# Gelu output's two parts in pairs of 2304 bytes, mixer A's in rows of 1280, conv states kept in place

## Chip, cores and metric

The kernel runs on one core of a Trainium2 chip. The metric is the device time in microseconds. TensorE is called PE, VectorE DVE, ScalarE ACT, GpSimd POOL and the engine that issues most transfers SP. 

## What is computed

One inference step of a decoder layer, for a prompt of 256 positions and for 8 samples of one position each; both share the weights, so the kernel treats 264 columns ("tokens", TOK = 264) at once. D_MODEL is 2048, D_FF 5632.

```python
h = rms_norm(x, g_pre_mix);  qA,kA,vA,qB,kB,vB = split(h @ w_in)         # 2048 -> 4352
oA = sliding-window attention with sinks (qA, kA, vA)                     # 1024
oB = dilated sliding-window attention (qB, kB, vB)                        # 1024
x = x + rms_norm(concat(rms_norm(oA), rms_norm(oB)) @ w_out, g_post_mix)  # 2048 -> 2048
h = rms_norm(x, g_pre_ffn);  u = h @ w_gate;  up = h @ w_up               # 2048 -> 5632 each
c = conv_b + sum(conv_w[j] * u_pad[:, j:j + L] for j in range(3))
y = (gelu(c) * up) @ w_down                                               # 5632 -> 2048
x = x + rms_norm(y, g_post_ffn)
```

Besides x, the kernel returns keys and values of both mixers and the conv states: the last two rows of u of the prompt (2 columns per channel), and for each sample the two last rows of its padded u (16 columns per channel), where the first rows come from the input state_conv.

## The kernel before

Everything is float32. Each product with a weight is made of three matmuls: the weight block is split into a high part wh (rounded to float32r) and the rest wl, and so is the moving operand; the products high x high, high x low and low x high are summed in PSUM. mm3 (L1188, L1189, L1190) issues the three: `wh` with x, `wh` with xl, `wl` with x. All activations lie transposed in SBUF: 128 channels on the partitions, the channel block as first free index ("row"), the 264 tokens along the row. So one matmul has 128x128 weights and 264 moving columns.

Weights come in chunks of 128 x 1024 (512 KB) through a ring of four buffers, raw, in one order that SP issues: w_in (68 chunks), w_out for mixer A (16), w_out for mixer B (16), w_gate and w_up (176), w_down (88). For each chunk ACT writes wh (split, L426), DVE writes wl (split, L706), and PE runs 24 matmuls (4 channel blocks x 2 output tiles x 3, or for w_down 1 channel block x 8 output tiles x 3). Semaphores hi_ready, lo_ready and weights_used pass a chunk on. A table, PLAN, says behind which chunk each piece of attention work is done on each engine; it reaches through the w_in chunks and the mixer A chunks of w_out. The stages after that:

- Mixer A's half of the output projection, 16 chunks, `gemm(..., oBh, oBl, ...)`: the moving operand is mixer A's normed output, high part oBh and low part oBl (before that it is collected in oT0). Interleaved with it is the last of mixer B's attention. At its end stage "NF" and "G" norm mixer B's output: DVE takes a reciprocal (L850), and ACT and DVE write hh and hh[OT:] (L546, L859).
- Mixer B's half, with hh as both parts' buffer.
- Gate/up: 22 groups of 8 chunks, moving operand hh and hl. Per group DVE writes the gate product into U (L970, L971), ACT and DVE apply the three taps (cv), ACT the Gelu (ge), DVE multiplies by up; then ACT writes the high part into gh (L665) and DVE the rest into gl (L1001), two rows per group.
- Down: two halves of 44 chunks, one chunk per row kt of gh and gl. `down(c, kt, ...)` runs 8 output tiles x 3 matmuls on gh[:, kt] and gl[:, kt]. The first four and the last four kt of a half are written out; the others run in a loop of four with register addresses. In the second half the last two kt are interleaved tile by tile.
- The final norm and residual, and the output.

POOL keeps the conv states (window, L1143 to L1164). For each group i it copies the 16 old state columns per channel from par (the parameter table) into U (state_ready; DVE waits for it before it writes U), waits for u_ready, and copies the prompt's last two columns and the samples' two last columns of U into co (L1154, L1155; u_kept). Before the next group's state copy POOL waits for u_kept and conv_ready. At the end co goes out as one transfer, out_conv. POOL's queue also loads mixer B's cached keys and values (Kt, Vk; L1114, L1117, L1118) during attention.

Where buffers lie is decided by the order of allocation. Each partition's space starts with the scratch space for POOL's transfer descriptors (dynamic_dma_scratch_size, 8192 bytes) and 128 bytes of constants; every tensor starts on a multiple of 32 bytes behind the one before. hh and hl are declared with rows of ROW = 320 elements (1280 bytes) of which 264 are used, behind a pad `align`; oBh, oBl, gh and gl have rows of 264 elements (1056 bytes). The start of row k modulo 256, worked out by adding up the sizes:

| operand | before | after |
|---|---|---|
| wh, wl (each block of 128 columns) | 128 | 128 |
| hh, hl | 128 | 128 |
| oBh, oBl (row j) | 224 + 32 j, both | 192; 64 |
| gh (row kt) | 128 + 32 kt | 192 |
| gl (row kt) | 32 kt | 64 |

Of the kernel before, what the change touches and what calls it, by code (L numbers as in the profile page):

```python
# [21 lines left out]
F32 = mybir.dt.float32  # L22
F32R = mybir.dt.float32r
# [4 lines left out]
P = 128  # L28
D_MODEL, D_FF = 2048, 5632
HD, H_A, KV_A, H_B = 64, 16, 2, 16  # L30
SEQ, NDEC, PAST = 256, 8, 2048
TOK = SEQ + NDEC
ROW = 320
ROT, THETA, EPS = 16, 500000.0, 1e-6
SCALE = HD ** -0.5
WINDOW_A = 128
# [4 lines left out]
OT = 8  # L41
FT = D_FF // P
# [28 lines left out]
C_ST = C_CB + FT  # L71
# [119 lines left out]
def build(nc, d):  # L191

    ctx = ExitStack()
    with ctx:
        def sem(name):
            return ctx.enter_context(nc.semaphore(name))

        def sb(name, shape, dt=F32, into=ctx):
            return into.enter_context(nc.sbuf_tensor(name, shape, dt))
# [6 lines left out]
        par = sb("par", [P, N_PAR])  # L206
# [7 lines left out]
        with ExitStack() as over:  # L214
            hh = sb("hh", [P, MT, ROW], F32R, over)[:, :, 0:TOK]
        ysq = sb("ysq", [P, MT, ROW])[:, :, 0:TOK]

        with ExitStack() as over:
            hl = sb("hl", [P, MT, ROW], F32R, over)[:, :, 0:TOK]
        yT = sb("yT", [P, MT, ROW])[:, :, 0:TOK]  # L220

        with ExitStack() as att:
            def sa(name, shape, dt=F32):
                return sb(name, shape, dt, att)
            tab = sa("tab", [P, N_TAB])
            oBh = sa("oBh", [P, OT, TOK], F32R)
            with ExitStack() as over:
                oT0 = sb("oT0", [P, OT, TOK], F32, over)
            oBl = sa("oBl", [P, OT, TOK], F32R)
            qs = sa("qs", [P, 4, 2, TOK])  # L230
            ks = sa("ks", [P, 2, 2, TOK])
            vT = sa("vT", [P, 2, TOK])
            vn = sa("vn", [P, 2, 2, 256])
            vdec = sa("vdec", [NDEC, P])
            v8 = sa("v8", [NDEC, 256])
            Qsel = sa("Qsel", [P, 260])
            QselA = sa("QselA", [P, 288])
            pT = sa("pT", [P, 384])
            oR = sa("oR", [P, 256])
            kA = sa("kA", [P, TOK])  # L240
            kdup = sa("kdup", [P, KV_A, TOK])
            vnA = sa("vnA", [P, 2, P])
            oT1 = sa("oT1", [P, OT, TOK])
            sq4 = sa("sq4", [P, 4, TOK])
            part = sa("part", [P, 2, TOK])
            Sm = sa("Sm", [P, 4, 384])
            PT = sa("PT", [P, 2, 384])
            r1 = sa("r1", [P, 2, TOK])
            sh = sa("sh", [P, 2, TOK])
            small = sa("small", [P, 128])  # L250
            bP = sa("bP", [P, KB])
            with ExitStack() as a2:
                xsq = sb("xsq", [P, MT, TOK], F32, a2)
            with ExitStack() as a2:
                KtA = sb("KtA", [P, NDEC, KA], F32, a2)
                VtA = sb("VtA", [65, 2, NDEC, P], F32, a2)
                aP = sb("aP", [P, KA], F32, a2)
                aPT = sb("aPT", [65, 256], F32, a2)
            with ExitStack() as a2:
                Kt = sb("Kt", [P, NDEC, KB], F32, a2)  # L260
                Vk = sb("Vk", [P, 3, NDEC, P], F32, a2)

        NU = SEQ + 2 + 3 * NDEC
        with ExitStack() as ffn:
            with ExitStack() as over:
                sqx = sb("sqx", [P, MT, TOK], F32, over)
            gh = sb("gh", [P, FT, TOK], F32R, ffn)
            gl = sb("gl", [P, FT, TOK], F32R, ffn)
            U = sb("U", [P, 2, NU], F32, ffn)
            cv = sb("cv", [P, 2, NU - 2], F32, ffn)  # L270
            ge = sb("ge", [P, 2, TOK], F32, ffn)
            up = sb("up", [P, 2, TOK], F32, ffn)
            co = sb("co", [P, FT, 2 + 2 * NDEC], F32, ffn)
            sq, sqa = ge, up
        U_dec = U[:, :, SEQ + 2:NU].rearrange("p k (s c) -> p k s c", c=3)

# [55 lines left out]
        state_ready, u_ready, tap_ready, conv_ready = (sem(n) for n in ("state_ready", "u_ready", "tap_ready", "conv_ready"))  # L332
        u_kept = sem("u_kept")
# [9 lines left out]
        stored, other_stored = sem("stored"), sem("other_stored")  # L343
# [694 lines left out]
        def _(pool):  # L1038
            line = Line(pool, pool_line)
            G = nc.gpsimd  # L1040
# [104 lines left out]
            def window(i):  # L1145

                if not isinstance(i, int) or i > 0:
                    pool.wait_ge(conv_ready, i)
                    pool.wait_ge(u_kept, i)
                G.tensor_copy(U_dec[:, :, :, 0:2],  # L1150
                              par[:, bass.ds(i * (32) + C_ST, 32)].rearrange("p (k s c) -> p k s c", k=2, c=2)
                              ).then_inc(state_ready, 1)
                pool.wait_ge(u_ready, i + 1)
                line.do(G.tensor_copy(co[:, bass.ds(i * 2, 2), 0:2], U[:, :, SEQ:SEQ + 2]))  # L1154
                G.tensor_copy(co[:, bass.ds(i * 2, 2), 2:2 + 2 * NDEC].rearrange("p k (s c) -> p k s c", c=2),  # L1155
                              U_dec[:, :, :, 1:3]).then_inc(u_kept, 1)

            window(0)
            with pool.Fori(0, G_FF - 1) as i:
                line.loop(i, 1)  # L1160
                window(i + 1)
            line.end(G_FF - 1)
            pool.wait_ge(u_kept, G_FF)
            G.dma_start(d["out_conv"], co[:]).then_inc(other_stored, 16)  # L1164
            pool.wait_ge(gl_ready, G_FF)
            clear_squares()
            for k in range(MT // 4):
# [5 lines left out]
            for jj in range(OUT_V, MT // 2):  # L1173
                y2, x2 = yT[:, 2 * jj:2 * jj + 2], xT[:, 2 * jj:2 * jj + 2]
                line.step(G.tensor_tensor(y2, y2, rB[:].unsqueeze(1).to_broadcast([P, 2, TOK]), ALU.mult))
                G.tensor_tensor(y2, y2, x2, ALU.add).then_inc(out_ready[jj], 1)
            pool.wait_ge(other_stored, 32)
            pool.wait_ge(kv_stored[0], 32)
            pool.wait_ge(kv_stored[1], 32)
            pool.wait_ge(v_stored, 16 * 5)  # L1180
# [2 lines left out]
        def _(pe):  # L1183
# [241 lines left out]
            for m in range(2):  # L1425
                bank = 2 * ((G_IN + G_OUT + 1) % 2) + m
                for c, (n, slot, _) in enumerate(ends):
                    for k in range(4):
                        ins = mm3(ps[:, bank, 0:TOK], (slot, 256 * k + P * m), hh[:, 4 * c + k], hh[:, OT + 4 * c + k],
                                  c + k == 0, (c, k) == (1, 3))  # L1430
                    if m == 1:
                        ins.then_inc(weights_used, 1)
                if m == 0:
                    ins.then_inc(y_tile, 1)
                    pe.wait_ge(ysq_used, SUMS)
                    pe.wait_ge(ysq_ready, G_OUT - 1)
                    for j, x in enumerate((sqa[:, 0], sqa[:, 1], sq[:, 0], sq[:, 1])):
                        ins = nc.tensor.matmul(ps[32 * j:32 * j + 32, B_M, 0:TOK], ones[:, 0:32], x, start=True, stop=True)
                    ins.then_inc(ysum_ready, 1)
# [88 lines left out]
            for m in range(8):  # L1528
                for j, (n, slot, _) in enumerate(ends):
                    kt = FT - 2 + j  # L1530
                    ins = mm3(ps[:, (m + 4) % 8, 0:TOK], (slot, P * m), gh[:, kt], gl[:, kt], False, j == 1)
                    if m == 7:
                        ins.then_inc(weights_used, 1)
                if m < 7:
                    ins.then_inc(down_done, 1)
                if m == 4:
                    pe.wait_ge(ysq_used, SUMS + 1 + MT // 4)
                    pe.wait_ge(down_v, MT // 2 + 1)
                    pe.wait_ge(ysq2_ready, MT // 2 + 2)
                    for k, x in enumerate((sqa[:, 0], sqa[:, 1], ysq[:, 8], ysq[:, 9])):  # L1540
                        nc.tensor.matmul(ps[32 * k:32 * k + 32, 4, 0:TOK], ones[:, 0:32], x, start=True, stop=False)
                if m == 6:
                    pe.wait_ge(ysq2_ready, MT - 2)
                    for k in range(4):
                        ins = nc.tensor.matmul(ps[32 * k:32 * k + 32, 4, 0:TOK], ones[:, 0:32], ysq[:, 10 + k],
                                               start=False, stop=True)
                    ins.then_inc(quarters_ready, 1)
# [117 lines left out]
```

## Time and profile before

| | |
|---|---|
| time, median of 3 runs | 1175.93 us (1175.87 to 1176.43) |
| the profiled execution | 1176.16 us, of which the span of its instructions is 1174.4 us |
| busy: PE, DVE, ACT, POOL | 98%, 60%, 47%, 9% of the span |
| mean granted TensorE clock | 0.996 of full speed |
| DMA traffic | 222 MB, mean 189 GB/s |
| in-projection with attention | 0 to 277 us |
| output projection, mixer A, then B | 277 to 336, 336 to 384 us |
| gate/up | 391 to 901 us |
| down | 901 to 1159 us |

Times inside the span count from its first instruction. A busy PE tells little by itself, since matmuls are pipelined and each is shown with its whole duration; the distance between the starts of two matmuls is what one costs.

### The profile page before, as it was taken

How to read it: one execution, taken by the hardware profiler on the slowest of the kernel's cores; microseconds unless marked ns; L12 is line 12 of the kernel's file. 1: busy time of each engine (PE TensorE's matmuls, PEld its weight loads, DVE VectorE, ACT ScalarE, POOL GpSimd, SP SyncE). 2: the span in 40 equal slices, each digit the busy share in tenths (PEclk: the TensorE clock that was granted, in tenths of full speed). 3: DMA queues.
4: the chain of work that ended last, by engine and by line, in shares of the span. 5: the costliest groups of instructions: out<-in, count | busy, mean ns of one | idle time of the engine just before them, and what ended most of it. 6: DMA issues, size and time to landing. Idle time of an engine off the chain costs nothing.

```text
span 1174.4 us, 25613 instructions
## 1 busy us (share of the span) xinstructions
PE 1156.3 (98%) x9985; PEld 1123.8 (96%) x9985; DVE 700.8 (60%) x1055; ACT 553.1 (47%) x859; POOL 104.1 (9%) x162
## 2 busy tenths in 40 slices
PE   9999999999999999999999999999999999999995
PEld 8999889988999899999999999999999999999994
DVE  6877565674475976565656556565656444454445
ACT  7545555565455754454444444444444333343331
POOL 0100111111011010010011001000100000020001
PEclk9999999999999999999999999999999999999998
DMA  9646676667545355555555555545555655555542
GB/s 336 191 151 228 236 254 238 214 226 246 176 160 191 105 177 181 204 168 190 176 183 185 170 200 176 192 161 201 174 183 191 199 180 179 180 180 180 182 154 74
DMA packets 60499, 222.24 MB, mean 189 GB/s; under 512 B 7064, under 2 KB 9312, under 8 KB 58336
## 3 DMA queue, kind: packets, MB, share of 16 engines
q1 hardware_dynamic: 56032, 196.53, 50.2%
q0 software_dynamic: 4272, 24.94, 6.3%
q8 instruction: 37, 0.61, 0.2%
q10 hardware_dynamic: 144, 0.05, 0.0%
q14 instruction: 14, 0.11, 0.0%
HBM read 216.45 MB, written 5.00 MB: 189 GB/s over the span
## 4 chain that ended last, share of the span: by engine, by line
PE 92%; DVE 5%; ACT 2%; DMA 1%; issue 0%; SPq 0%; DVEq 0%
PE ps L1188 29%; PE ps L1189 28%; PE ps L1190 28%; DVE wl L706 1%; PE ps L1361 1%; PE ps L1279 1%; PE ps L1342 1%; PE ps L1270 1%; DMA raw<-in_w_in 1%; PE ps L1268 1%; PE ps L1297 0%; DVE yT L1035 0%; PE ps L1215 0%; DVE ps L1034 0%; PE ps L1462 0%
## 5 line engine op out<-in xcount | busy, mean ns | idle before, releaser
L1188 PE MATMUL ps<-hh,wh 128*128 128x264 f32 x2048 | 583.2, 285 | 1.7 <-DVE wl L878 1.1
L1190 PE MATMUL ps<-hh,wl 128*128 128x264 f32 x2048 | 576.6, 282 | 0.0
L706 DVE TENSOR_TENSOR wl<-raw,wh 128x1024 fp32r<-128x1024 f32 x363 | 438.3, 1225 | 182.4 <-ACT wh L426 181.9
L1189 PE MATMUL ps<-hl,wh 128*128 128x264 f32 x1920 | 540.6, 282 | 0.0
L426 ACT CAST wh<-raw 128x1024 fp32r<-128x1024 f32 x363 | 374.4, 1046 | 262.5 <-PE ps L1190 259.5
L1188 PEld LDWEIGHTS ps<-hh,wh 128*128 128x128 f32 x2048 | 383.7, 187 | 12.7 <-issue 11.2
L1190 PEld LDWEIGHTS ps<-hh,wl 128*128 128x128 f32 x2048 | 383.7, 187 | 0.0
L1189 PEld LDWEIGHTS ps<-hl,wh 128*128 128x128 f32 x1920 | 359.8, 187 | 0.1
L1189 PE MATMUL ps<-gl,wh 128*128 (+1 forms) x704 | 200.4, 285 | 0.0
L1188 PE MATMUL ps<-gh,wh 128*128 (+1 forms) x704 | 200.1, 284 | 0.0
L1190 PE MATMUL ps<-gh,wl 128*128 (+1 forms) x704 | 199.5, 283 | 0.0
L1188 PEld LDWEIGHTS ps<-gh,wh 128*128 128x128 f32 x704 | 132.5, 188 | 0.8 <-issue 0.8
L1189 PEld LDWEIGHTS ps<-gl,wh 128*128 128x128 f32 x704 | 132.6, 188 | 0.0
L1190 PEld LDWEIGHTS ps<-gh,wl 128*128 128x128 f32 x704 | 132.4, 188 | 0.0
L1154 POOL COPY co<-U 128x4 f32 (+1 forms) x22 | 21.1, 961 | 409.5 <-DVE U L971 409.5
L970 DVE TENSOR_TENSOR U<-ps,rB 128x512 f32<-128x512 f32 x22 | 15.2, 691 | 70.7 <-PE ps L1190 70.7
L655 ACT ACTIVATE cv<-U,par 128x280 f32<-128x280 f32 x44 | 25.0, 616 | 62.0 <-DVE U L971 62.0
L995 DVE TENSOR_TENSOR up<-ps,rB 128x528 f32<-128x528 f32 x21 | 14.9, 708 | 62.5 <-PE ps L1190 62.5
L665 ACT CAST gh<-up 128x528 f32 (+1 forms) x22 | 13.9, 634 | 71.3 <-DVE up L998 71.2
L980 DVE SCALAR_TENSOR_TENSOR cv<-U,par,cv 128x280 f32<-128x280 f32 x88 | 41.1, 507 | 9.8 <-ACT cv L655 6.8
L1188 PE MATMUL ps<-oBh,wh 128*128 128x264 f32 x128 | 37.7, 294 | 0.0
L478 ACT COPY PT<-ps 128x384 f32<-128x384 f32 x32 | 15.3, 478 | 46.4 <-PE ps L1279 46.4
(246 smaller groups left out, 896.7 us busy)
## 6 DMA issues: line engine op xcount, KB each, us to landing
raw<-in_w_gate SPq DMA_DIRECT2D x88, 512.0 KB, 3.7
raw<-in_w_up SPq DMA_DIRECT2D x88, 512.0 KB, 4.5
raw<-in_w_down SPq DMA_DIRECT2D x88, 512.0 KB, 3.5
raw<-in_w_in SPq DMA_DIRECT2D x67, 512.0 KB, 4.6
raw<-in_w_out SPq DMA_DIRECT2D x32, 512.0 KB, 3.6
Kt<-in_kb POOLq DMA_DIRECT2D x8, 1284.0 KB, 6.1
Vk<-in_vb POOLq DMA_DIRECT2D x8, 1024.0 KB, 6.8
out_y<-yT SPq DMA_DIRECT2D x8, 264.0 KB, 2.3
```

The lines of the kernel that those rows point to most:

```text
L426: nc.scalar.copy(wh[:, slot], raw[:, slot]).then_inc(hi_ready, 1)
L478: nc.scalar.copy(PT[:, h], ps[:, B_T, 0:384]).then_inc(pt_copied, 1)
L655: nc.scalar.activation(cv[:, k], U[:, k, 0:NU - 2], ACT.Identity, scale=par[:, bass.ds(i * 2 + (C_CW + k), 1)], bias=par[:, bass.ds(i * 2 ...
L665: nc.scalar.copy(gh[:, bass.ds(i * 2, 2)], up[:]).then_inc(gh_ready, 1)
L706: V.tensor_tensor(wl[:, slot], raw[:, slot], wh[:, slot].bitcast(F32), ALU.subtract).then_inc(lo_ready, 1)
L970: line.do(V.tensor_tensor(U[:, :, 2:2 + SEQ], ps[:, g:g + 2, 0:SEQ], wide(rB[:, 0:SEQ]), ALU.mult))
L980: ins = V.scalar_tensor_tensor(cv[:, k], U[:, k, tap:tap + NU - 2], par[:, bass.ds(i * 2 + (C_CW + FT * tap + k), 1)], cv[:, k], ALU.mult, ...
L995: V.tensor_tensor(up[:], ps[:, 2:4, 0:TOK], wide(rB[:]), ALU.mult).then_inc(up_taken, 1)
L1154: line.do(G.tensor_copy(co[:, bass.ds(i * 2, 2), 0:2], U[:, :, SEQ:SEQ + 2]))
L1188: nc.tensor.matmul(out, a, x, start=start, stop=False)
L1189: nc.tensor.matmul(out, a, xl, start=False, stop=False)
L1190: return nc.tensor.matmul(out, b, x, start=False, stop=stop)
```

## The change

- gh and gl become two views of one tensor gg, [128, 44, 2, 288]: row kt's high part and its low part lie 1152 bytes apart, and the pairs 2304 bytes. A pad of 16 elements (align_g) lies ahead of it.
- oBh, oT0 and oBl get rows of 320 elements, with pads of 56 and 32 elements ahead of them.
- The scratch space shrinks from 8192 to 4096 bytes, which makes the room (the last buffer now ends at 228928 bytes).
- co is gone. The prompt's two columns go to a small tensor cp; the samples' 16 columns per channel are written back over the state they came from, in par. They go out as two transfers, out_cp and out_cd, and the host puts both together.

```diff
@@ -31,6 +31,7 @@
 SEQ, NDEC, PAST = 256, 8, 2048
 TOK = SEQ + NDEC
 ROW = 320
+GROW = 288
 ROT, THETA, EPS = 16, 500000.0, 1e-6
 SCALE = HD ** -0.5
 WINDOW_A = 128
@@ -223,10 +224,12 @@
             def sa(name, shape, dt=F32):
                 return sb(name, shape, dt, att)
             tab = sa("tab", [P, N_TAB])
-            oBh = sa("oBh", [P, OT, TOK], F32R)
+            sb("align_o", [P, 56], F32, att)
+            oBh = sa("oBh", [P, OT, ROW], F32R)[:, :, 0:TOK]
+            sb("align_p", [P, 32], F32, att)
             with ExitStack() as over:
-                oT0 = sb("oT0", [P, OT, TOK], F32, over)
-            oBl = sa("oBl", [P, OT, TOK], F32R)
+                oT0 = sb("oT0", [P, OT, ROW], F32, over)[:, :, 0:TOK]
+            oBl = sa("oBl", [P, OT, ROW], F32R)[:, :, 0:TOK]
             qs = sa("qs", [P, 4, 2, TOK])
             ks = sa("ks", [P, 2, 2, TOK])
             vT = sa("vT", [P, 2, TOK])
@@ -264,13 +267,14 @@
         with ExitStack() as ffn:
             with ExitStack() as over:
                 sqx = sb("sqx", [P, MT, TOK], F32, over)
-            gh = sb("gh", [P, FT, TOK], F32R, ffn)
-            gl = sb("gl", [P, FT, TOK], F32R, ffn)
+            sb("align_g", [P, 16], F32, ffn)
+            gg = sb("gg", [P, FT, 2, GROW], F32R, ffn)
+            gh, gl = gg[:, :, 0, 0:TOK], gg[:, :, 1, 0:TOK]
             U = sb("U", [P, 2, NU], F32, ffn)
             cv = sb("cv", [P, 2, NU - 2], F32, ffn)
             ge = sb("ge", [P, 2, TOK], F32, ffn)
             up = sb("up", [P, 2, TOK], F32, ffn)
-            co = sb("co", [P, FT, 2 + 2 * NDEC], F32, ffn)
+            cp = sb("cp", [P, FT, 2], F32, ffn)
             sq, sqa = ge, up
         U_dec = U[:, :, SEQ + 2:NU].rearrange("p k (s c) -> p k s c", c=3)
 
@@ -1147,13 +1151,11 @@
                 if not isinstance(i, int) or i > 0:
                     pool.wait_ge(conv_ready, i)
                     pool.wait_ge(u_kept, i)
-                G.tensor_copy(U_dec[:, :, :, 0:2],
-                              par[:, bass.ds(i * (32) + C_ST, 32)].rearrange("p (k s c) -> p k s c", k=2, c=2)
-                              ).then_inc(state_ready, 1)
+                state = par[:, bass.ds(i * 32 + C_ST, 32)].rearrange("p (k s c) -> p k s c", k=2, c=2)
+                G.tensor_copy(U_dec[:, :, :, 0:2], state).then_inc(state_ready, 1)
                 pool.wait_ge(u_ready, i + 1)
-                line.do(G.tensor_copy(co[:, bass.ds(i * 2, 2), 0:2], U[:, :, SEQ:SEQ + 2]))
-                G.tensor_copy(co[:, bass.ds(i * 2, 2), 2:2 + 2 * NDEC].rearrange("p k (s c) -> p k s c", c=2),
-                              U_dec[:, :, :, 1:3]).then_inc(u_kept, 1)
+                line.do(G.tensor_copy(cp[:, bass.ds(i * 2, 2)], U[:, :, SEQ:SEQ + 2]))
+                G.tensor_copy(state, U_dec[:, :, :, 1:3]).then_inc(u_kept, 1)
 
             window(0)
             with pool.Fori(0, G_FF - 1) as i:
@@ -1161,7 +1163,8 @@
                 window(i + 1)
             line.end(G_FF - 1)
             pool.wait_ge(u_kept, G_FF)
-            G.dma_start(d["out_conv"], co[:]).then_inc(other_stored, 16)
+            G.dma_start(d["out_cp"], cp[:]).then_inc(other_stored, 16)
+            G.dma_start(d["out_cd"], par[:, C_ST:]).then_inc(other_stored, 16)
             pool.wait_ge(gl_ready, G_FF)
             clear_squares()
             for k in range(MT // 4):
@@ -1174,7 +1177,7 @@
                 y2, x2 = yT[:, 2 * jj:2 * jj + 2], xT[:, 2 * jj:2 * jj + 2]
                 line.step(G.tensor_tensor(y2, y2, rB[:].unsqueeze(1).to_broadcast([P, 2, TOK]), ALU.mult))
                 G.tensor_tensor(y2, y2, x2, ALU.add).then_inc(out_ready[jj], 1)
-            pool.wait_ge(other_stored, 32)
+            pool.wait_ge(other_stored, 48)
             pool.wait_ge(kv_stored[0], 32)
             pool.wait_ge(kv_stored[1], 32)
             pool.wait_ge(v_stored, 16 * 5)
@@ -1640,9 +1643,9 @@
     arrays["vb"] = asc(k.reshape(NDEC, 3, P, OT, P).transpose(3, 2, 1, 0, 4))
     outs = {
         "out_y": (P, MT, TOK), "out_ka": (P, TOK), "out_va": (P, TOK),
-        "out_kb": (4, P, 2, TOK), "out_vb": (4, P, 2, TOK), "out_conv": (P, FT, 2 + 2 * NDEC),
+        "out_kb": (4, P, 2, TOK), "out_vb": (4, P, 2, TOK), "out_cp": (P, FT, 2), "out_cd": (P, FT * 2 * NDEC),
     }
-    nc = bacc.Bacc("TRN2", target_bir_lowering=False, num_devices=1, dynamic_dma_scratch_size=8192)
+    nc = bacc.Bacc("TRN2", target_bir_lowering=False, num_devices=1, dynamic_dma_scratch_size=4096)
     d = {n: nc.dram_tensor("in_" + n, a.shape, F32, kind="ExternalInput").ap() for n, a in arrays.items()}
     d.update({n: nc.dram_tensor(n, s, F32, kind="ExternalOutput").ap() for n, s in outs.items()})
     build(nc, d)
@@ -1651,14 +1654,15 @@
     y = r["out_y"].transpose(2, 1, 0).reshape(TOK, D_MODEL)
     ka, va = r["out_ka"].T.reshape(TOK, KV_A, HD), r["out_va"].T.reshape(TOK, KV_A, HD)
     kb, vb = (r[n].transpose(3, 0, 2, 1).reshape(TOK, H_B, HD) for n in ("out_kb", "out_vb"))
-    cv = r["out_conv"].transpose(1, 0, 2).reshape(D_FF, 2 + 2 * NDEC)
+    cp = r["out_cp"].transpose(1, 0, 2).reshape(D_FF, 2)
+    cd = r["out_cd"].reshape(P, FT, NDEC, 2).transpose(1, 0, 2, 3).reshape(D_FF, NDEC, 2)
...
-        asc(cv[:, 0:2].T[None, None]),
+        asc(cp.T[None, None]),
...
-        asc(cv[:, 2:].reshape(D_FF, NDEC, 2).transpose(1, 2, 0)[None]),
+        asc(cd.transpose(1, 2, 0)[None]),
```

## Rows read from the trace of the kernel before

**Rows 1.** The page: busy time of PE and the other engines, and the last chain's shares.

```profile
PE 1156.3 (98%) x9985; PEld 1123.8 (96%) x9985; DVE 700.8 (60%) x1055; ACT 553.1 (47%) x859; POOL 104.1 (9%) x162
...
PE 92%; DVE 5%; ACT 2%; DMA 1%; issue 0%; SPq 0%; DVEq 0%
```

**Rows 2.** Windows: start:end, length, busy us and instructions per engine, clock, DMA share, GB/s.

```profile
500.00:600.00 100.00, 100.00 (x836) 100.00 (x835) 61.44 (x75) 46.34 (x59) 9.78 (x14) 1.00 0.53 181
1000.00:1100.00 100.00, 100.00 (x824) 100.00 (x823) 46.19 (x42) 38.23 (x43) 8.26 (x4) 1.00 0.56 179
```

**Rows 3.** Timeline (start, duration in us) of PE: first matmuls of kt 0-8, 10, 11, last.

```profile
900.89 0.28 PE L1188 MATMUL ps<-gh,wh 128*128 128x264 f32 x1
...
903.81 0.28 PE L1188 MATMUL ps<-gh,wh 128*128 128x264 f32 x1
...
906.74 0.28 PE L1188 MATMUL ps<-gh,wh 128*128 128x264 f32 x1
...
909.62 0.28 PE L1188 MATMUL ps<-gh,wh 128*128 128x264 f32 x1
...
912.56 0.28 PE L1188 MATMUL ps<-gh,wh 128*128 x1
...
915.48 0.28 PE L1188 MATMUL ps<-gh,wh 128*128 x1
...
918.41 0.29 PE L1188 MATMUL ps<-gh,wh 128*128 x1
...
921.33 0.28 PE L1188 MATMUL ps<-gh,wh 128*128 x1
...
924.27 0.28 PE L1188 MATMUL ps<-gh,wh 128*128 x1
...
930.09 0.28 PE L1188 MATMUL ps<-gh,wh 128*128 x1
...
932.98 0.28 PE L1188 MATMUL ps<-gh,wh 128*128 x1
...
1151.94 0.28 PE L1188 MATMUL ps<-gh,wh 128*128 128x264 f32 x1
```

**Rows 4.** Timeline of PE, and one row of DVE, over mixer A's half of the output projection.

```profile
277.32 0.37 PE L1188 MATMUL ps<-oBh,wh 128*128 128x264 f32 x1
...
325.42 1.80 DVE L850 RECIPROCAL rms<-rms 128x264 f32<-128x264 f32 x1 [4.38 <-ACT rms L539]
...
327.28 0.29 PE L1188 MATMUL ps<-oBh,wh 128*128 128x264 f32 x1
...
336.07 0.28 PE L1188 MATMUL ps<-oBh,wh 128*128 128x264 f32 x1
...
342.57 0.39 PE L1188 MATMUL ps<-hh,wh 128*128 128x264 f32 x1 [0.21 <-DVE wl L706]
```

**Rows 5.** Timeline of POOL, and one row of DVE, around the last group's conv states.

```profile
871.05 1.02 POOL L1150 COPY U<-par 128x32 f32 x1 [2.33 <-DVE cv L980]
...
889.65 0.69 DVE L970 TENSOR_TENSOR U<-ps,rB 128x512 f32<-128x512 f32 x1 [3.54 <-PE ps L1190]
...
890.61 1.00 POOL L1154 COPY co<-U 128x4 f32 x1 [18.54 <-DVE U L971]
891.55 0.20 POOL L1155 COPY co<-U 128x32 f32 x1
892.05 0.60 POOL L1164 DMA_DIRECT2D out_conv<-co  x1 [0.30 <-POOL co L1155]
904.30 0.53 POOL L1132 MEMSET up<- 128x528 f32 x1 [11.65 <-DVE gl L1001]
```

**Rows 6.** Kt: its loads, Qsel's copy behind the first, and line L1342's matmuls (min/median/max, first and last start).

```profile
Kt<-in_kb POOLq DMA_DIRECT2D x8, 1284.0 KB, 6.1
...
114.00 0.20 POOL L1073 COPY Qsel<-qs 64x8 f32<-64x8 f32 x1
...
L1342 PE MATMUL ps<-Kt,Qsel x128: 433/433/458, 118.6 to 293.7; 128*32 128x321 f32 x128
```

## The prediction

> **What bounds the kernel now.** I read the page first: TensorE (PE) is busy 98% of a span of 1174.4 us, and the chain that ended last is 92% PE [rows 1]. So the time is, nearly everywhere, the number of matmuls times the distance from one start to the next. The duration of one matmul (0.28 us [rows 3]) says nothing of that distance, because matmuls overlap. The windows do: equal stretches of 100 us, in which PE never rests and the granted clock is full, hold 836 matmuls in the gate/up stage and 824 in the down stage [rows 2]. A window counts also what reaches into it, some three matmuls, so the distances are about 120 and 121.6 ns. Both stages issue the same instruction (128x128 weights, 264 moving columns, three per product). They differ in where the moving operand lies: gate/up reads hh and hl in rows of 1280 bytes, down reads gh and gl in rows of 1056.
>
> The timeline shows what the difference hangs on. In the down stage 24 matmuls in a row read one row pair, gh[kt] and gl[kt], so the first of every 24 starts a new kt. Their starts [rows 3] give, as 24 distances: kt 0 2.92 us, kt 1 2.93, kt 2 2.88, kt 3 2.94, kt 4 2.92, kt 5 2.93, kt 6 2.92, kt 7 2.94, and again kt 10 2.89. I took the starts of all 86 whole blocks from the timeline (from 900.89 to 1151.94, 2064 matmuls) and averaged them by kt mod 8; per matmul they come to 121.5, 121.2, **120.3** (kt mod 8 = 2), 122.3, 121.8, 122.2, 121.6, 122.2 ns, and blocks of one residue agree within 0.1 ns (0 and 1 within 0.8). A row of 1056 bytes is 4 x 256 + 32, so kt mod 8 is exactly the start address modulo 256, in steps of 32: gh at 128 + 32 kt, gl at 32 kt. Whether the address comes from a register or is fixed makes no difference: kt 0 to 3 are written out at the start of each half and the rest run in a loop of four, which cannot make a period of eight.
>
> **The change, part by part.**
>
> *Gelu output in pairs of 2304 bytes.* 2304 is 9 x 256, so every kt gets the same pair of start addresses modulo 256: high 192, low 192 + 1152 = 64. The weight buffers stay at 128, because the 4096 bytes taken off the scratch space are a multiple of 256. That pair (192, 64) is what kt = 2, 10, 18, ... have today. So the trace of before already holds the changed state, in one block of eight, and I forecast that all 88 blocks take what these take: 906.74 to 909.62, 930.09 to 932.98, mean 2.887 us. Today 86 blocks run from 900.89 to 1151.94 [rows 3], 251.05 us or 2.919 each. The gain is 88 x (2.919 - 2.887) = **2.8 us**. Nothing else can hold it up: within the stage PE waits for nobody, and the other engines would only have to follow 1.1% faster. Bounds: if the pairs ran at the gate/up distance of 120.0, 2112 x (121.6 - 120.0) = 3.4 us; if they ran as the second best residue, 121.2, 2112 x 0.4 = 0.9 us.
>
> *Mixer A's output in rows of 1280.* The same pair: oBh at 192, oBl at 64, for all eight rows; today both stand at 224 + 32 j. 384 matmuls read them. Between 327.28 and 336.07 three blocks of 24 take 8.79 us, 122.1 ns each [rows 4]. The stage starts at 277.32, but its last quarter, from 324.9 on, is not PE's: there the chain goes through the reciprocal at 325.42 and VectorE's splits, and PE finally waits at 342.57 for a weight block [rows 4]. What PE gains behind 324.5 only lengthens that wait. That leaves 288 matmuls x (122.1 - 120.3) = **0.5 us**. Bounds: 0, if the gaps left there by interleaved attention work are what counts, and 0.7 at 384 matmuls.
>
> *The attention tensors behind them* move by 96 modulo 256. Kt's eight rows lie 1284 bytes apart and its matmuls still take 433/433/458 ns minimum, median and maximum [rows 6], so these matmuls show no such dependence. I price it at nothing; the bound is a loss of the down stage's kind, 2 ns on each matmul that is no product with a streamed weight (9985 [rows 1] less 364 weight blocks x 24 = 1249): 2.5 us, and a gain of the same kind. Since the ones that can be seen lose nothing, I keep half a microsecond of it in the range.
>
> *Writes in other rows.* ScalarE writes gh, VectorE writes gl and oBl, now with other distances between rows, the same elements and the same count. They lie under PE (VectorE is busy 60%, ScalarE 47% [rows 1]): nothing. Were the cover gone, 22 groups with some 0.2 us each would be 4 us.
>
> *Conv states in place.* GpSimd (POOL) keeps three copies per group: state into U, two columns into cp instead of co, and the sixteen others back into par. They took 1.02, 1.00 and 0.20 us [rows 5]; a register that has to be made again for the third could cost 0.8 us more. Behind the third copy on POOL stands the next group's state copy, for which VectorE waits. It ends at 872.07 while VectorE's write beside it starts only at 889.65 [rows 5]: 17.6 us of cover, so nothing. The one output transfer becomes two; the second costs POOL one more issue of 0.60 us behind the first at 892.05, and POOL then waits 11.65 us for VectorE before its next instruction at 904.30 [rows 5]. Nothing.
>
> *Scratch space 4096 instead of 8192 bytes.* The software queue of POOL loads Kt (1284 KB, 6.1 us to landing [rows 6]). If it needed the space, its issues would wait; today they do not. I price it at nothing and keep the case as a rival.
>
> Sum: 2.8 + 0.5 = 3.3 us. The profiled execution took 1176.16, so it would become 1172.9; the median of the runs is 1175.93, 0.2 lower, hence **1172.6 us**. A difference within 0.2% (2.35 us) is what a measurement of this kernel can hardly tell from none.
>
> **Where a rule says otherwise.** The down stage's distances depend on the start address modulo 256, by up to 2 ns of 122 [rows 3]. The Trainium skill, "SBUF — State Buffer", section "Specifications (TRN2)", has cachelines of 16 bytes and full bandwidth where at least two accesses hit each line. Every row here starts on a multiple of 32 and is read contiguously, so by that rule no row is better than another and the change gives 0, that is 1175.9. The trace disagrees, by those 2 ns.
>
> **Rivals.**
>
> *No gain (1175.9).* The mechanism: the distance is not set by the residue modulo 256 but by something that only coincides with it, say the distance between the high and the low row (46464 bytes today, 1152 after), and the new pairs run at today's mean of 121.6. For: no row of today has this pair distance. Against: gh and gl keep one distance through the whole stage and still run at eight different paces, and hh and hl, 20480 bytes apart, run at 120.0 [rows 2]. The page on SBUF named above would have this outcome too.
>
> *Partial (1174.9).* The pairs run as today's second best residue: 0.9 us from the down stage, 0.1 from mixer A. For: residues modulo 512 of the two parts relative to each other differ from today's. Against: kt 2 and kt 10 lie 8448 bytes apart, 256 modulo 512, and agree.
>
> *Slower, by POOL's queue (1180.4).* With half the scratch space the loads of Kt and Vk wait for room. Qsel, made right behind the copy into the first Kt, is ready at 114.2 and its matmuls start at 118.6 [rows 6]: 4.4 us of cover. From there on a later landing costs PE what it is late, and it decides once it has eaten the 3.3 and 2.35 more, that is from 10 us late on. With three times today's landing (12.2 us more) the first load alone stalls PE 7.8 us: 1180.4. For: nothing in the rows. Against: the eight loads land in 6.1 us (median) behind their issue for 1284 KB [rows 6], and the output of 396 KB takes POOL 0.60 us to issue [rows 5], with no sign that either waits for a place.
>
> A bad pair of addresses could do it too, but from 122.8 ns on (2112 x 1.2 = 2.5 us more), and the worst residue of today is 122.3.
>
> **How the numbers follow.** Forecast 0.83, no gain 0.07, partial 0.06, slower 0.04. The forecast's own spread is 1171.7 (both upper bounds: 3.4 + 0.7 = 4.1) to 1173.6 (2.3 us gained: the oBh part nothing and a fifth of the down part given back). To hold the time 8 times in 10 the range is 1171.7 to 1173.9, a little into the partial case. Faster by over 0.2% needs 1173.58 or less: most of the forecast, 0.81. Within 0.2%: the rest of it, no gain and partial, 0.15. Slower: 0.04.
>
> **What the profile after would show.** In 100 us of the down stage 833 or 834 matmuls instead of 824, and every kt's block 2.88 to 2.89 us, with no period of eight. From the first gg matmul to the 87th block 248.3 us instead of 251.05. The windows of gate/up unchanged, at 836. From 277.3 to 324 about 0.5 us shorter, and the wait near 342.5 longer by 0.1 to 0.3. POOL's copies into par up to 1 us, with nobody waiting. Blocks at 121.6 would refute the first step; a longer landing of Kt, or a PE wait on it, would show the scratch rival; a longer split or cast on ScalarE or VectorE would show the writes.

## The result and the profile after

16 runs of the changed kernel have a median of 1172.43 us, 16 of the kernel before, timed beside them, 1176.05; the ratio is 0.9963 with a 95% interval of 0.9950 to 0.9976. Put on the 1175.93 of the prediction it gives 1171.6, a tenth below the range's end of 1171.7: faster, as forecast, and by more than forecast. The profiled execution took 1172.26 us with a span of 1170.5 (before 1176.16 and 1174.4), 3.9 us less. Single runs of either kernel also come out over 1181, four of the 16 of the kernel before and one of the 16 of the changed one; what that is was found only in the experiments. The ratio takes them in. Medians alone give 1172.43 / 1176.05 = 0.9969, which put on 1175.93 is 1172.3, inside the range.

The page of the changed kernel: busy times and the chain's shares, as in [rows 1].

```profile
PE 1153.2 (99%) x9985; PEld 1120.9 (96%) x9985; DVE 700.9 (60%) x1055; ACT 553.2 (47%) x859; POOL 104.4 (9%) x163
...
PE 92%; DVE 5%; ACT 2%; DMA 0%; issue 0%; SPq 0%; DVEq 0%
```

PE is the bound as before. Windows of PE alone (length, busy us and matmuls, clock, DMA share, GB/s), against [rows 2]:

```profile
500.00:600.00 100.00, 100.00 (x836) 1.00 0.56 183
1000.00:1100.00 100.00, 100.00 (x836) 1.00 0.58 183
```

Gate/up is what it was. Down went from 824 to 836, not to the 833 or 834 that I had named: it now runs at the same distance as gate/up. The timeline shows it block by block (first matmuls of kt 0, 1, 2, 3 of the first half, of kt 42 of the second, and the last matmul), against [rows 3]:

```profile
900.43 0.28 PE L1191 MATMUL ps<-gg,wh 128*128 128x264 f32 x1
...
903.31 0.28 PE L1191 MATMUL ps<-gg,wh 128*128 128x264 f32 x1
...
906.19 0.28 PE L1191 MATMUL ps<-gg,wh 128*128 128x264 f32 x1
...
909.07 0.28 PE L1191 MATMUL ps<-gg,wh 128*128 128x264 f32 x1
...
1148.11 0.28 PE L1191 MATMUL ps<-gg,wh 128*128 128x264 f32 x1
...
1155.34 0.28 PE L1193 MATMUL ps<-gg,wl 128*128 128x264 f32 x1
```

Every block takes 2.880 us, 120.0 ns per matmul, kt 2 as well as the others. 86 blocks take 1148.11 - 900.43 = 247.68 us against 251.05 before. First to last matmul of the stage is 254.91 against 258.35 (900.89 to 1159.24): 3.44 us gained.

Mixer A's half, and the wait behind it, against [rows 4]:

```profile
276.79 0.37 PE L1191 MATMUL ps<-oBh,wh 128*128 128x264 f32 x1
...
324.56 1.80 DVE L854 RECIPROCAL rms<-rms 128x264 f32<-128x264 f32 x1 [4.30 <-ACT rms L543]
...
335.01 0.28 PE L1191 MATMUL ps<-oBh,wh 128*128 128x264 f32 x1
...
341.71 0.39 PE L1191 MATMUL ps<-hh,wh 128*128 128x264 f32 x1 [0.42 <-DVE wl L710]
```

The stage starts 0.53 us earlier, which is no work of the change (below), and takes 58.22 us from its first to its last group of three against 58.75, as forecast. But only part of that is gained in time: the reciprocal comes 0.86 us earlier, 0.33 of it gained inside the stage, where 0.5 was forecast. The rest went, as forecast, into the wait for the weight block, which grew from 0.21 to 0.42 us. And the down stage's first matmul comes only 0.46 us earlier (900.43 against 900.89). So of the 0.86 us another 0.40 was lost between 342 and 384, in mixer B's half: its windows below show why.

POOL around the last conv states, against [rows 5], and Kt, against [rows 6]:

```profile
870.58 1.02 POOL L1155 COPY U<-par 128x32 f32 x1 [2.33 <-DVE cv L984]
...
890.14 1.00 POOL L1157 COPY cp<-U 128x4 f32 x1 [18.54 <-DVE U L975]
891.09 0.21 POOL L1158 COPY par<-U 128x32 f32 x1
891.59 0.60 POOL L1166 DMA_DIRECT2D out_cp<-cp  x1 [0.29 <-POOL par L1158]
892.18 0.56 POOL L1167 DMA_DIRECT2D out_cd<-par  x1
903.86 0.54 POOL L1136 MEMSET up<- 128x528 f32 x1 [11.12 <-DVE gg L1005]
...
L1345 PE MATMUL ps<-Kt,Qsel x128: 433/433/458, 118.0 to 293.0; 128*32 128x321 f32 x128
...
Kt<-in_kb POOLq DMA_DIRECT2D x8, 1284.0 KB, 6.1
```

The copy into par takes what the copy into co took, the second issue 0.56 us inside a wait that shrinks by as much, and Kt lands in 6.1 us as before with half the scratch space. The casts and subtractions that write gg kept their median durations (634 and 709 ns before and after).

### The profile page after: what moved, and what is told of

The parts are those of the page before. It is cut to its first block, busy times and chain, and to the rows that moved or that the text cites. A ratio compares the mean times of both kernels' runs of the same rounds, so it can differ in the third digit from the quotient of the medians.

```text
span 1170.5 us, 25593 instructions
## 1 busy us (share of the span) xinstructions
PE 1153.2 (99%) x9985; PEld 1120.9 (96%) x9985; DVE 700.9 (60%) x1055; ACT 553.2 (47%) x859; POOL 104.4 (9%) x163
## 4 chain that ended last, share of the span: by engine, by line
PE 92%; DVE 5%; ACT 2%; DMA 0%; issue 0%; SPq 0%; DVEq 0%
PE ps L1191 29%; PE ps L1192 28%; PE ps L1193 28%; DVE wl L710 1%; PE ps L1364 1%; PE ps L1282 1%; PE ps L1345 1%; PE ps L1273 1%; PE ps L1271 1%; DMA raw<-in_w_in 0%; PE ps L1300 0%; DVE yT L1039 0%; PE ps L1218 0%; DVE ps L1038 0%; PE ps L1465 0%
## 5 line engine op out<-in xcount | busy, mean ns | idle before, releaser
L1192 PE MATMUL ps<-gg,wh 128*128 (+1 forms) x704 | 199.9, 284 | 0.0
L1191 PE MATMUL ps<-gg,wh 128*128 (+1 forms) x704 | 199.5, 283 | 0.0
L1193 PE MATMUL ps<-gg,wl 128*128 (+1 forms) x704 | 195.7, 278 | 0.0
L1191 PEld LDWEIGHTS ps<-gg,wh 128*128 128x128 f32 x704 | 132.1, 188 | 0.9 <-issue 0.9
L1193 PEld LDWEIGHTS ps<-gg,wl 128*128 128x128 f32 x704 | 132.4, 188 | 0.0
L1192 PEld LDWEIGHTS ps<-gg,wh 128*128 128x128 f32 x704 | 132.1, 188 | 0.0
L1157 POOL COPY cp<-U 128x4 f32 (+1 forms) x22 | 21.2, 962 | 409.6 <-DVE U L975 409.6
L669 ACT CAST gg<-up 128x528 f32 (+1 forms) x22 | 14.0, 636 | 71.2 <-DVE up L1002 71.1
```

Of the source, the lines that this page charges most:

```text
L669: nc.scalar.copy(gh[:, bass.ds(i * 2, 2)], up[:]).then_inc(gh_ready, 1)
L1157: line.do(G.tensor_copy(cp[:, bass.ds(i * 2, 2)], U[:, :, SEQ:SEQ + 2]))
L1191: nc.tensor.matmul(out, a, x, start=start, stop=False)
L1192: nc.tensor.matmul(out, a, xl, start=False, stop=False)
L1193: return nc.tensor.matmul(out, b, x, start=False, stop=stop)
```

## The experiments

Distances per matmul that are not in a fence are means over the stage's whole blocks of 24 in the named kernel's timeline. A moving row is "64 ahead of the weights" when its start address less that of a weight block is 64 modulo 256, and "level" when it is 0. The expectations call "residue theory" the claim that the pair of start addresses modulo 256 sets the settled distance.

**One part alone.** Three kernels, each the change less two of its parts or less one.

down_only:

```diff
 # the changed kernel, but
-            sb("align_o", [P, 56], F32, att)
-            oBh = sa("oBh", [P, OT, ROW], F32R)[:, :, 0:TOK]
-            sb("align_p", [P, 32], F32, att)
+            oBh = sa("oBh", [P, OT, TOK], F32R)
 ...   (oT0 and oBl likewise)
```

> The pairs of 2304 bytes, the conv states in place and the smaller scratch space; mixer A's output keeps its rows of 1056 bytes. Residue theory (the settled distance belongs to the start pair 192, 64): down stage 254.9 us from first to last matmul against 258.35 before, every block of 24 at 2.880 us, mixer A's half of the output projection at 122 ns per matmul as before, total 3.4 us less than before. Rival (the gain of the changed kernel comes in part from attention tensors moved by 96 bytes): down the same, but the start of mixer A's half stays at 277.3 as before and does not come 0.5 us earlier.

oB_only:

```diff
 # the kernel before, but
+            sb("align_o", [P, 56], F32, att)
+            oBh = sa("oBh", [P, OT, ROW], F32R)[:, :, 0:TOK]
+            sb("align_p", [P, 32], F32, att)
 ...   (oT0 and oBl likewise; dynamic_dma_scratch_size=4096)
```

> Mixer A's output in rows of 1280 bytes and the smaller scratch space alone; Gelu output and conv states as before. Residue theory: mixer A's half from first to last matmul 58.4 to 58.5 us against 59.0 before, down stage 258.3 as before, total 0.1 to 0.6 us less, within what can be told. Rival (mixer B's half then falls into the 121.3 ns pattern, as it did in the changed kernel): 36 us of it cost 0.5 us more, and the total is the same as before within 0.1.

conv_only:

```diff
 # the changed kernel, but
-            gg = sb("gg", [P, FT, 2, GROW], F32R, ffn)
+            gh = sb("gh", [P, FT, TOK], F32R, ffn)
+            gl = sb("gl", [P, FT, TOK], F32R, ffn)
 ...   (and oBh, oT0, oBl in rows of TOK)
```

> Conv states in place and the smaller scratch space alone. Forecast: no change within 0.1%, down stage 258.3 us, Kt landing at 6.1 us, PE waits as before. Scratch rival: later landings and a PE wait on Kt or Vk, total longer by the wait.

conv_only: 1175.90 us, ratio 0.9998 (0.9989 to 1.0007). Down 824 matmuls per window, mixer B's half at 120.0. The conv states and the scratch space are worth nothing. This kernel's mixer A half starts at 276.82, and down_only's, with the same attention layout, at 277.29; over all traces it starts anywhere from 276.7 to 278.2. So the half microsecond by which the changed kernel starts earlier differs from execution to execution and is no gain of the change.

oB_only: the ten runs are six from 1175.47 to 1177.65 and four from 1180.92 to 1181.56; ratio of the comparison 1.0014 (1.0002 to 1.0027). The upper six are where the kernel before is. Mixer A's half, its 16 blocks with the attention work between them, went from 59.12 to 58.38 us, and 15 blocks of mixer B's half from 44.35 to 44.99: the wait near 342 grew by 0.2, and the blocks behind it ran at 121.3 ns instead of 120.0, 0.4 us more. The rival that I had written beside the expectation holds: one term pays for the other. The profiled execution, at 1181.09, was one of the upper four. Its windows:

```profile
500.00:600.00 100.00, 100.00 (x827) 1.00 0.54 178
1000.00:1100.00 100.00, 100.00 (x825) 1.00 0.56 180
```

Gate/up, whose layout nobody touched, is slow here; down, which reads the rows of the kernel before, is as in that kernel: 251.03 us for 86 blocks against 251.05.

down_only: twelve runs, six from 1172.27 to 1173.40 and six from 1180.89 to 1182.26, nothing between, so that the ratio (1.0005, 0.9984 to 1.0027) is a mean of two things. Its profiled execution was one of the upper group. Windows of it:

```profile
500.00:600.00 100.00, 100.00 (x826) 1.00 0.52 177
1000.00:1100.00 100.00, 100.00 (x825) 1.00 0.57 180
```

The clock is full, PE never rests, the addresses of hh and hl are those of the kernel before, and yet gate/up holds 826 matmuls instead of 836, and so over its whole length: its last 4032 matmuls take 489.7 us instead of 484.4. Down runs at 121.5 ns. Neither side of down_only's expectation had this. So the kernel was profiled once more.

> The kernel down_only once more, since its single runs fell in two groups, 1172.3 to 1173.4 and 1180.9 to 1182.3. Two-paces theory (one program, one layout, two self-sustaining patterns of the matmul stream, chosen when the stream starts after the last interruption near 420 us): either 1172.5 with gate/up and down at 120.0 ns, or 1181.5 with 121.3 and 121.5 ns as in its first profile, nothing in between. Rival (the layout of down_only is what costs, 121.3 always): gate/up at 121.3 again, and 1172.5 cannot come with such a profile.

```profile
500.00:600.00 100.00, 100.00 (x836) 1.00 0.55 182
1000.00:1100.00 100.00, 100.00 (x835) 1.00 0.58 184
```

1172.55 us, and both stages at 120.0 ns. One program, two paces, 8.6 us apart. In the timeline of the slower one the starts of gate/up follow each other in a pattern that repeats every five matmuls (116, 120, 121, 126, 124 ns), in the faster one at 120 each; in down the faster one repeats 121, 123, 116. A pattern, once begun, holds for all of gate/up, through some 4000 matmuls.

This also says what the change is worth in the slower case. With gate/up slow, 86 blocks of down take 250.7 us with the new pairs (down_only) and 251.0 with the rows of before (oB_only), nearly the same, where with gate/up fast they take 247.7 and 251.05. So the gain of 3.4 us is there in the executions near 1172 only, and those near 1181 gain a few tenths.

**What chooses the pattern.** In every trace so far the gate/up stream is last interrupted at about 419 us by the matmul of ones (L1485 before), and the pattern that follows it stays. one_more_break adds an interruption.

```diff
 # the changed kernel, in ffn(1, 4) on PE
+                    if bank and c == 1:
+                        nc.tensor.matmul(ps[:, 7, 0:P], ones[:], ones[:], start=True, stop=True)
```

> The changed kernel with one more fp32 matmul of ones between two chunks at the start of gate/up (near 425 us), a thing that costs 0.3 to 0.5 us by itself. If the last interruption chooses the pattern: the share of slow runs changes, from 1 in 16 to anything, and each run is either near 1172.9 or near 1181.9. If the pattern belongs to the layout: all runs near 1172.9, as in the changed kernel, with at most one in ten slow.

Ten runs: seven from 1180.17 to 1181.70, three from 1172.58 to 1174.31. The changed kernel has 1 of 16 over 1180, but from another comparison, and the kernel before had 11 of 23 in the same comparison, so the share proves little. The trace says more. In the profiled one the 24 matmuls ahead of the inserted one follow each other at 120 ns, and behind it the slower pattern begins and lasts to the end (timeline of PE; L1490 is the inserted matmul, in two passes):

```profile
422.60 0.28 PE L1192 MATMUL ps<-hl,wh 128*128 128x264 f32 x1
422.72 0.28 PE L1193 MATMUL ps<-hh,wl 128*128 128x264 f32 x1
422.84 0.38 PE L1490 MATMUL ps<-ones 128*128 128x128 f32 x2
422.98 0.37 PE L1191 MATMUL ps<-hh,wh 128*128 128x264 f32 x1
423.19 0.28 PE L1192 MATMUL ps<-hl,wh 128*128 128x264 f32 x1
423.30 0.28 PE L1193 MATMUL ps<-hh,wl 128*128 128x264 f32 x1
423.42 0.28 PE L1191 MATMUL ps<-hh,wh 128*128 128x264 f32 x1
423.55 0.29 PE L1192 MATMUL ps<-hl,wh 128*128 128x264 f32 x1
```

and its windows:

```profile
500.00:600.00 100.00, 100.00 (x827) 1.00 0.53 176
1000.00:1100.00 100.00, 100.00 (x826) 1.00 0.55 179
```

So behind two passes of ones, 0.14 us of PE, the stream of one execution went over from the faster pattern to the slower, while in none of the other traces it changes within gate/up after 420 us. A restart of the stream can change the pattern, and what it leaves stays. Whether every restart draws anew, and how often it draws which, these runs do not tell: three of the ten stayed near 1173.

**Is it the pair?** Two kernels move gg alone and leave each pair the same for all rows.

```diff
 # the changed kernel; pair_224_96 has 24, pair_0_128 has 32
-            sb("align_g", [P, 16], F32, ffn)
+            sb("align_g", [P, 24], F32, ffn)
```

> The changed kernel with gg moved by 32 bytes: every pair starts at 224 and 96 modulo 256, which is what kt 3, 11, ... had before (122.3 ns per matmul). Residue theory: the whole down stage runs at 122.3 ns, 258.2 us, and the gain is gone. Rival (any pair that stays the same settles at 120.0; before, the change of residue every 24 matmuls kept it from settling): 120.0 ns, 254.9 us.

> The changed kernel with every pair of gg at 0 and 128 modulo 256, what kt 4, 12, ... had before (121.8 ns per matmul). Residue theory: down stage at 121.8, 257.2 us. Rival (only some pairs are slow when they stay, the blocks of before also paid for the change from one pair to the next): 120.0, 253.5 us over the 88 blocks.

The windows of pair_224_96, then of pair_0_128:

```profile
500.00:600.00 100.00, 100.00 (x835) 1.00 0.55 180
1000.00:1100.00 100.00, 100.00 (x821) 1.00 0.57 180
```

```profile
500.00:600.00 100.00, 100.00 (x836) 1.00 0.54 179
1000.00:1100.00 100.00, 100.00 (x820) 1.00 0.57 180
```

Both 122.2 ns in down, 1177.82 and 1178.17 us, one run each. Pairs in rows of 2304 bytes gain nothing by themselves: with gg 32 bytes further on, the down stage takes 259.6 us from first to last matmul, against 258.35 before and 254.9 in the changed kernel. (Both executions also start mixer A's half 1.0 and 1.4 us later than the changed kernel's did, so the whole times overstate it.) The residue theory holds for (224, 96) to a tenth (122.3 read from the blocks of kt mod 8 = 3), and for (0, 128) to 0.4 ns (121.8 read). Constancy alone does not bring 120.0.

**Residue of what?** Three kernels move the weights.

weights_192:

```diff
 # the changed kernel, but
+        sb("align_w", [P, 16])
         wh = sb("wh", [P, RING, CH], F32R)
 ...
-        sb("align", [P, 16])
```

> The changed kernel with the weight buffers wh and wl at 192 instead of 128 modulo 256, hh, hl and gg where they were. If the moving operand's own residue decides: down stage 120.0 and gate/up 120.0 (or 121.3) as before. If the distance between weights and moving operand decides: the down stage becomes what a pair at (128, 0) was with weights at 128, 121.5, and gate/up what (64, 64) is, between 120 and 124.

all_plus_64:

```diff
 # the changed kernel, but
+        sb("align_w", [P, 16])
         wh = sb("wh", [P, RING, CH], F32R)
```

> Everything from the weight buffers on moved by 64 bytes, nothing moved against anything else. If distances decide: 120.0 in gate/up and down and about 1172.4, or, in the slow pattern, 121.3 and 121.5 and 1181. If absolute residues decide: down at 122.2 and over 1176.

hh_minus_64:

```diff
 # weights_192, but
-            sb("align_o", [P, 56], F32, att)
+            sb("align_o", [P, 72], F32, att)
 ...
-            sb("align_g", [P, 16], F32, ffn)
+            sb("align_g", [P, 32], F32, ffn)
```

> Weights at 192, mixer A's output and gg at (0, 128), hh and hl at 128: against the weights, gg and oB stand as in the changed kernel (64 and 192 ahead), hh and hl 64 bytes behind (192 ahead) instead of level. If the distance to the weights decides: down stage 120.0 ns (250.6 us over 87 blocks) although the pair (0, 128) took 122.2 with weights at 128. If the absolute residue decides: 122.2 again. On the pattern of gate/up: if this pair has no slow pattern, all runs near 1172; if it has, two groups, 1172 and 1181; both are open.

weights_192, gg at (192, 64) as in the changed kernel and the weights 64 bytes on: down 121.8 ns, 1175.69 us. Its windows:

```profile
500.00:600.00 100.00, 100.00 (x835) 1.00 0.56 183
1000.00:1100.00 100.00, 100.00 (x824) 1.00 0.57 180
```

all_plus_64, gg at (0, 128) as in pair_0_128 but the weights moved with it: 120.0 ns, 1172.40 us. Its windows:

```profile
500.00:600.00 100.00, 100.00 (x836) 1.00 0.54 183
1000.00:1100.00 100.00, 100.00 (x835) 1.00 0.57 182
```

The same pair (0, 128) gives 820 matmuls per 100 us with the weights at 128 and 835 with the weights at 192. What counts is how far the moving rows start ahead of the weight blocks, modulo 256. pair_224_96, pair_0_128, weights_192 and all_plus_64 were executed once each; that one of the 121.8 and 122.2 is a rarer pattern of a layout that can also run faster is not excluded.

hh_minus_64: twelve runs, five from 1171.71 to 1172.52 and seven from 1174.45 to 1175.61, none near 1181; ratio 0.9958 (0.9941 to 0.9975) against a kernel before that came out over 1180 in 11 of its 23 runs there. The windows of a run at 1175.52:

```profile
500.00:600.00 100.00, 100.00 (x835) 1.00 0.56 183
1000.00:1100.00 100.00, 100.00 (x826) 1.00 0.54 180
```

Gate/up at 120.0, down at 121.5, at the same distance to the weights at which it ran at 120.0 in all_plus_64. So down has two patterns of its own. The lower group, 3 us below, is where down at 120.0 would put it; no run of it was traced. With hh and hl 192 ahead of the weights no run shows the slower pattern of gate/up. The opposite case:

```diff
 # hh_192_64: the changed kernel, but
-        sb("align", [P, 16])
+        sb("align", [P, 32])
 ...   (behind ysq)
+        sb("align_h", [P, 32])
 ...   (align_o 72, align_g 32: oB and gg stay at 192 and 64)
```

> The changed kernel with hh at 192 and hl at 64 modulo 256 too, so that gate/up reads the same kind of pair as down. If this pair has no second, slower pattern: all runs near 1172.0 to 1172.5 and none near 1181. If it has one like the pair (128, 128): the runs stay in two groups 5 to 9 us apart. If the slow pattern is the pair's only one in gate/up: all near 1180.

```profile
500.00:600.00 100.00, 100.00 (x826) 1.00 0.54 178
1000.00:1100.00 100.00, 100.00 (x826) 1.00 0.57 180
```

All twelve runs from 1181.29 to 1182.70. The pair that is best in down is the worst of the three tried in gate/up: 121.5 ns in the profiled run, all twelve times alike, and down went on at 121.5. In all traces with this pair in down, 120.0 comes only behind a gate/up at 120.0 from level hh and hl, and 121.5 behind the others. That the pattern in which the stream arrives decides is a guess from this, not shown.

**How often each pattern comes.** Last, the changed kernel once more, and a break ahead of down.

> The changed kernel itself, timed once more. If the share of the slower pattern belongs to the layout: at most one or two runs in ten near 1181, the rest 1171.7 to 1173. If it is chance or the chip: several near 1181, as with down_only (6 of 12).

> hh_minus_64 with one fp32 matmul of ones between gate/up and down, 0.2 to 0.4 us by itself. If a start of the stream chooses the down stage's pattern: gate/up stays at 120.0 and the runs keep falling in two groups, about 1172.5 and 1175.8, with another share than the 7 of 12 in the upper group. If down inherits gate/up's state and nothing else: the same share, or all in one group that the inserted matmul does not touch.

after_again, the changed kernel once more: ten of twelve runs from 1171.47 to 1172.86, two at 1182.2; ratio 0.9965 (0.9942 to 0.9988). In all, 3 of its 28 runs were over 1179, and 27 of 107 of the kernel before, where the share went from 1 of 28 on one chip to 11 of 23 on another. That share therefore belongs to more than the layout. The layout may have a part in it: in the one comparison on one chip where the kernel before had 1 of 28 and conv_only 0 of 11 over 1180, oB_only had 4 of 10 and down_only 6 of 12. How much of that is layout stays open. In the profiled run at 1171.47 mixer B's half ran at 120.0 behind its wait; in that of 1172.26 at 121.3. Windows of mixer B's half, first of the changed kernel, then of after_again:

```profile
345.00:375.00 30.00, 30.00 (x250) 1.00 0.62 198
```

```profile
345.00:375.00 30.00, 30.00 (x252) 1.00 0.65 203
```

This is where mixer A's gain went in the changed kernel: 44.98 us for the 15 blocks against 44.35 before, 0.2 of it the longer wait and 0.4 the pattern. It is no accident of one run: of the seven traces with mixer A's new rows and level hh and hl six have 121.3 ns here, and the four with mixer A's old rows all have 120.0.

hh_minus_64_break puts the matmul of ones ahead of down:

```diff
 # hh_minus_64, ahead of `for half in range(2)` on PE
+            nc.tensor.matmul(ps[:, 7, 0:P], ones[:], ones[:], start=True, stop=True)
```

Four runs from 1172.30 to 1172.78 and six from 1175.49 to 1176.42: two groups, in nearly the same shares as without it. It does not tell whether the interruption or the arrival chooses in down. hh_minus_64 is the steadier kernel (none of 22 runs of its two forms over 1176.5) but not the faster one: its twelve average 1173.9, the changed kernel's 28, from other comparisons, 1173.3.

## Why the prediction was wrong, and where it was right

- **That PE's stream is the bound and the start address sets its distance.** Right, and shown both ways: another pair, 122.2 ns; the right pair, 120.0. It is the start against the weights', not the start by itself.
- **"I forecast that all 88 blocks take what these take".** This step failed, in size. The blocks of kt 2, 10, 18 take 2.887 us where they stand between other pairs; when every block has that pair the stream settles at 2.880. The term is 3.4 us, not 2.8. The 120.3 ns was the mean of a block that starts out of step each time: in the trace of before the first six distances in the block of kt 2 are 121, 125, 122, 121, 120, 118 ns, and from there on 121, 122, 117 repeat, which is 120.0. The trace had the settled pace in it, and I had it in view as the upper bound of the term, and chose the mean. For (0, 128) the same reading was off the other way, by 0.4 ns, so a block of 24 amid others finds the best pair and sizes the rest only roughly.
- **Mixer A's 0.5 us, with mixer B's half left out of the sum.** Up to the reciprocal 0.33 us was gained in the profiled execution, 0.5 in those of oB_only and after_again. That mixer B's half would stay as it was, a term of nothing without a reason given, was wrong: behind the wait it fell into the slower pattern and gave 0.4 back. What is left of mixer A's rows in the profiled execution is -0.1 us.
- **One pace for each layout.** The whole sum rests on this, and it failed too. Gate/up, which the sum leaves alone, runs at 120.0 or 121.3 ns at one layout, and an execution is 5 to 9 us longer by it.
- **The range.** The wrong size of the down term does not carry the time out of it. From the profiled executions the terms are 3.44 (down) + 0.33 (mixer A) - 0.40 (mixer B) = 3.4 us, where the sum has 3.3: two errors of over half a microsecond cancel, and that the total comes so near is luck. The other 0.53 of the 3.9 us is the earlier start, no gain. The ratio's 1171.6 comes of the third error: four of 16 runs over 1181 stand against one of 16. Without them the means are 1175.97 and 1172.37, a ratio of 0.9969, that is 1172.3. (The range's end is itself 0.1 lower than its terms give: 1175.93 - 4.1 = 1171.8.)
- **"The weight buffers stay at 128".** True, and more important than said: weights_192 loses the whole gain of the down stage (258.6 us from first to last matmul) with the same operand addresses.
- **Attention tensors, writes, conv states, scratch.** Priced at nothing; conv_only and the rows show nothing.
- **The rivals.** "No gain" is refuted with its mechanism: pair_224_96 has the same 1152 bytes between high and low row as the changed kernel, and runs at 122.2 ns instead of 120.0. The slower rival by a bad pair had its point at 122.8 ns; no fixed pair reached it. The slow case that really occurs, 5 to 9 us by the pattern of the stream, was not among the rivals, though one run in four of the kernel before came out over 1180.
- **The rule on cachelines.** The Trainium skill, "SBUF — State Buffer", section "Specifications (TRN2)", has cachelines of 16 bytes that need two hits each for full bandwidth. By that rule, as the prediction worked it out for contiguous rows, pair_224_96 and the changed kernel are the same; they differ by 4.6 us in the down stage, 2.2 ns per matmul. The measurement decides.

## What to carry to other kernels

When identical matmuls come at unlike distances in two stages, sort the distances by start address; what matters here is the moving rows' start against the weights', so move them together or not at all. A sample from a mixed stream finds the best layout, and its settled pace has to be run, or read from the end of the sample. And before a gain of 0.3% is believed, look whether single runs fall in groups, and compare group with group: a few thousand matmuls without a break can hold either of two paces, and a ratio of means then measures their shares as well.

## What the runs showed of the hardware

- One stream of 128x128 weights and 264 columns at full clock has two steady paces at one layout: 120.0 and 121.3 ns in gate/up with level rows, 120.0 and 121.5 ns in down with (64, 192). Over 484 and 255 us they are 5.3 and 3.1 us apart.
- Behind a single matmul of another kind (0.14 us) the stream of one execution went from 120 to 121.3 ns and stayed there for the following 480 us of gate/up (one_more_break).
- Ahead of the weights, modulo 256, high and low: level (0, 0) has both paces; (192, 192) no run near 1181 among 23 of three kernels; (64, 192) 121.5 in gate/up, 120.0 or 121.5 in down; (96, 224) and (128, 0) 122.2; (0, 128) 121.8 (the last three from one execution each).
- Why the distance between two reads matters at all, no run here shows.
